# Attention and merges with 128-row contractions, values of two heads in one product, an order mask over 66 keys

## The edit

- The products of the merges (`seen_by_second`, `merge_second`, `seen_by_third`, `merge_third`) contract over all 128 rows, where they contracted over 24, 32 or 64. The operands' further rows are zero: GpSimd clears `m_mem[64:128]` at the start and `inv`, `seen_2`, `seen_3` and rows 96 to 127 of `x_t_blocks` after the window; `merge_mx` is replaced by `seen_2` and `seen_3`.
- The values of two heads are weighed in one product of 128 rows, 128 columns of values and 132 columns of probabilities (two heads side by side), of which ScalarE copies the two wanted 64x66 corners to `fox_o` (`take_weighed`, once for each pair of heads). Before, every head had its own product with 64 columns of values and 96 columns of probabilities, and one copy stood at the end.
- The order mask is added by one product over the last 66 keys instead of two over all 528; keys ahead of the core's prefix are masked through a row (`unseen`) that is added to the key's part of the gate.
- The twelve `keep_warm` products are gone.
- Some waits move: `v_b` is cleared after the eighth head's probabilities are turned instead of the sixth's, `k_d` after the last `merge_second`.

```diff
--- before.py
+++ after.py
@@ -281,7 +281,7 @@
             with ExitStack() as g_rows:
                 g_hl = sb(g_rows, "g_hl", [P, 2 * G_HALF], F32R)
             fq_head = sb(mixing, "fq_head", [P, FOX_HEADS, OWN])
-            ident_r = sb(mixing, "ident_r", [TP, OWN], F32R)
+            ident_r = sb(mixing, "ident_r", [P, OWN], F32R)
             n_hl = sb(mixing, "n_hl", [P, L], F32R)
             sel_r = sb(mixing, "sel_r", [P, SELECTS, P], F32R)
             n_root = sb(mixing, "n_root", [R_GRP, 2 * G_HALF])
@@ -309,15 +309,16 @@
                 tanh_out = sb(window, "tanh_out", [P, L])
             inv_t_wide = sb(mixing, "inv_t", [TP, 2, NT, ITEM])
             x_own = sb(mixing, "x_own", [P, KD, OWN])
-            x_t_blocks = sb(mixing, "x_t_blocks", [TP, 2, SYSTEMS, TB])
-            inv = sb(mixing, "inv", [2 * TB, 2, SYSTEMS, 2 * TB])
-            merge_mx = sb(mixing, "merge_mx", [TP, 2, SYSTEMS // 2 * 2 * TB])
+            x_t_blocks = sb(mixing, "x_t_blocks", [P, 2, SYSTEMS, TB])
+            inv = sb(mixing, "inv", [P, 2, SYSTEMS, 2 * TB])
+            seen_3 = sb(mixing, "seen_3", [P, 2, MERGE * 2 * TB])
             with ExitStack() as attention:
                 neg_max = sb(attention, "neg_max", [OWN, FOX_HEADS])
                 p_sum = sb(attention, "p_sum", [OWN, FOX_HEADS])
                 p_rec = sb(attention, "p_rec", [OWN, FOX_HEADS])
-                prob_t = sb(attention, "prob_t", [TP, 2, NT * OWN + OWN_PAD])
+                prob_t = sb(attention, "prob_t", [P, 2, NT * 2 * OWN])
                 prob = sb(attention, "prob", [OWN, 3, L])
+                seen_2 = sb(attention, "seen_2", [P, 2, MERGE * TB])
             state = sb(mixing, "state", [P, 2, HEADS, DH])
             v_b = sb(mixing, "v_b", [TP, 2, HH, DH])
             k_d = sb(mixing, "k_d", [TP, 2, HH, DH])
@@ -347,12 +348,13 @@
         ps = ctx.enter_context(nc.psum_tensor("ps", [P, 8, 512], F32))
 
 
-        v_tok = v_mem[0:TP, :].rearrange("p (t c) -> p t c", t=NT)
+        v_tok = v_mem[:].rearrange("p (t c) -> p t c", t=NT)
 
         st = [m_mem[0:R_END, i * L:(i + 1) * L] for i in range(4)]
         stat = m_mem[0:S_END, 4 * L:5 * L]
-        f_sum, nf_sum = (m_mem[0:R_GRP, i * L:(i + 1) * L] for i in (5, 6))
-        m_t = m_mem[0:T, :].rearrange("p (h c j t) -> p h c j t", h=2, c=NT, j=HH)
+        f_sum, nf_sum, unseen = (m_mem[0:R_GRP, i * L:(i + 1) * L] for i in (5, 6, 7))
+        m_all = m_mem[:].rearrange("p (h c j t) -> p h c j t", h=2, c=NT, j=HH)
+        m_t = m_all[0:T]
 
         UNIT_PLACES = [ring[:, i, :] for i in range(RING)] + [v_mem[:, :], m_mem[:, :]]
         UNIT_PLACES += [late[:, i, :] for i in range(len(LATE_PLACES))]
@@ -451,8 +453,8 @@
             at = PARAM["q_taps"] + i * HEADS
             return prm[:, at:at + HEADS].unsqueeze(2).broadcast_to([P, HEADS, OWN])
 
-        mask_raw = own_root[0:OWN, :, :].rearrange("p k t -> p (k t)")
-        mask_r = n_hl[0:TP, :]
+        mask_raw = own_root[0:OWN, 0, :]
+        mask_r = n_hl[:, 0:OWN]
 
         LANE_HEADS = slice(HEADS - 2, HEADS)
         lanes = [b[0:LANES, :, :].rearrange("p a t -> p (a t)")[:, 0:TB * TB].rearrange("p (s t) -> p s t", t=TB)
@@ -559,7 +561,7 @@
                     sp.wait_ge(sem("o_raw"), 2)
                 if place == V_PLACE and not LAST_THERE[n]:
 
-                    sp.wait_ge(sem("fox_taken"), 1)
+                    sp.wait_ge(sem("fox_taken"), FOX_BLOCKS)
                 there = UNIT_PLACES[place][:, 0:len(units) * UNIT].rearrange("p (u w) -> p u w", w=UNIT)
                 sp.dma_start(there, w_units[at:at + len(units)].rearrange("u p w -> p u w")
                              ).then_inc(sem(f"w_loaded{place}"), 16)
@@ -573,11 +575,13 @@
         @block.gpsimd
         def _(pool):
             pool.dma_start(prm[:], params).then_inc(sem("params_loaded"), 16)
-            nc.gpsimd.memset(v_tok[64:TP, :, :], 0.0).then_inc(sem("pool_start"), 1)
+            nc.gpsimd.memset(v_tok[64:P, :, :], 0.0).then_inc(sem("pool_start"), 1)
             pool.wait_ge(sem("pool_start"), 1)
             for rows in (n_hl, g_hl):
                 nc.gpsimd.memset(rows[2 * R_GRP:P, :].bitcast(F32), 0.0).then_inc(sem("pool_start"), 1)
             pool.wait_ge(sem("pool_start"), 3)
+            nc.gpsimd.memset(m_mem[2 * TB:P, :], 0.0).then_inc(sem("pool_start"), 1)
+            pool.wait_ge(sem("pool_start"), 4)
             pool.wait_ge(sem(f"x_loaded{X_PARTS - 1}"), 16)
             pool.dma_start(cst[:], consts).then_inc(sem("const_loaded"), 16)
             pool.dma_start(sel_raw[:], selects).then_inc(sem("selects_loaded"), 16)
@@ -614,17 +618,28 @@
                         pool.dma_start(tri_solved[half], lanes[half]).then_inc(sem("tri_stored"), 16)
 
             pool.wait_ge(sem("kv_done"), len(KV))
-            nc.gpsimd.memset(inv[0:TB, :, :, TB:], 0.0).then_inc(sem("inv_zeroed"), 1)
+            nc.gpsimd.memset(inv[:, 0, :, :], 0.0).then_inc(sem("inv_zeroed"), 1)
             pool.wait_ge(sem("inv_zeroed"), 1)
-            nc.gpsimd.memset(inv_t_wide[:], 0.0).then_inc(sem("inv_zeroed"), 1)
-            pool.dma_start(x_own[:], x_t[:, :, O0:]).then_inc(sem("x_own"), 16)
-
+            nc.gpsimd.memset(x_t_blocks[TP:P, :, :, :], 0.0).then_inc(sem("inv_zeroed"), 1)
             pool.wait_ge(sem("inv_zeroed"), 2)
             pool.wait_ge(sem("tri_stored"), 32)
+            nc.gpsimd.memset(seen_2[:], 0.0).then_inc(sem("inv_zeroed"), 1)
+            pool.wait_ge(sem("inv_zeroed"), 3)
+            nc.gpsimd.memset(inv_t_wide[:], 0.0).then_inc(sem("inv_zeroed"), 1)
+            pool.wait_ge(sem("inv_zeroed"), 4)
+            nc.gpsimd.memset(inv[:, 1, :, :], 0.0).then_inc(sem("inv_zeroed"), 1)
+            pool.wait_ge(sem("inv_zeroed"), 5)
+            nc.gpsimd.memset(seen_3[:], 0.0).then_inc(sem("inv_zeroed"), 1)
+            pool.dma_start(x_own[:], x_t[:, :, O0:]).then_inc(sem("x_own"), 16)
+
+            pool.wait_ge(sem("inv_zeroed"), 6)
+
             pool.wait_ge(sem("woven"), 2 * HEADS)
-            for buf in (k_d, resid, u_new, v_b):
+            for buf in (resid, u_new, k_d, v_b):
+                if buf is k_d:
+                    pool.wait_ge(sem("change_second"), len(MERGES))
                 if buf is v_b:
-                    pool.wait_ge(sem("prob_turned"), FOX_HEADS - 2)
+                    pool.wait_ge(sem("prob_turned"), FOX_HEADS)
                 nc.gpsimd.memset(buf[:], 0.0).then_inc(sem("rec_zeroed"), 1)
 
 
@@ -807,8 +822,9 @@
                     o = ps[0:OWN, half, 0:HL]
                     at = slice(half * HL, (half + 1) * HL)
                     nc.tensor.matmul(o, fq_head[:, h, :], fk[:, h // 2, at], start=True, stop=False)
-                    nc.tensor.matmul(o, sel_r[:, h, 0:OWN], nf_hl[:, at], start=False, stop=False)
-                    mm = nc.tensor.matmul(o, ident_r[:], mask_r[:, at], start=False, stop=True)
+                    mm = nc.tensor.matmul(o, sel_r[:, h, 0:OWN], nf_hl[:, at], start=False, stop=half == 0)
+                    if half:
+                        mm = nc.tensor.matmul(o[:, HL - OWN:], ident_r[:], mask_r, start=False, stop=True)
                 mm.then_inc(sem("scored"), 1)
 
             def turn_probs(h):
@@ -820,15 +836,16 @@
                                              const("ident", OWN, OWN))
                 mm.then_inc(sem("prob_turned"), 1)
 
-            def weigh_values(h):
-                pe.wait_ge(sem("prob_t"), h + 1)
-                r0 = FOX_DIM * (h % 2)
-                o = ps[r0:r0 + FOX_DIM, 3, (h // 2) * OWN:(h // 2) * OWN + WIDE]
+            def weigh_values(b):
+
+                pe.wait_ge(sem("prob_t"), 2 * b + 2)
+                if b:
+                    pe.wait_ge(sem("fox_taken"), b)
                 for t in range(NT):
-                    mm = nc.tensor.matmul(o, v_tok[:, t, h * FOX_DIM:(h + 1) * FOX_DIM],
-                                          prob_t[:, h % 2, t * OWN:t * OWN + WIDE], start=(t == 0), stop=(t == NT - 1))
+                    mm = nc.tensor.matmul(ps[:, 3, 0:2 * OWN], v_tok[:, t, b * P:(b + 1) * P],
+                                          prob_t[:, b % 2, t * 2 * OWN:(t + 1) * 2 * OWN], start=(t == 0),
+                                          stop=(t == NT - 1))
                 mm.then_inc(sem("weighed"), 1)
-
 
             pe.wait_ge(SIDE_FREE, SIDE_NO[("fk_norm", FOX_BLOCKS - 1)] + 1)
             wait_taken(pe, len(KV) - 2)
@@ -846,20 +863,22 @@
                 if n >= 2:
                     pe.wait_ge(sem("mx_second"), n - 1)
                 for i, half, q, c, j in systems_of(n):
-                    mm = nc.tensor.matmul(ps[B1, 4 + n % 2, i * TB:(i + 1) * TB], m_t[B0, half, c, j, B1], inv[B0, half, q, B0],
-                                          start=True, stop=True)
+                    mm = nc.tensor.matmul(ps[B1, 4 + n % 2, i * TB:(i + 1) * TB], m_all[:, half, c, j, B1],
+                                          inv[:, half, q, B0], start=True, stop=True)
```

(78 more changed lines are left out.)

## The program it belongs to

```python
# attention: s = q k * scale + F_q - F_k, order mask, softmax, values
s = jnp.einsum('bhqd,bkhd->bhqk', q_blk, kp) * scale
s = s + F_blk[..., :, None] - Fk[:, :, None, :]
mask = (kpos[None, :] <= qpos[:, None]) & key_valid[None, :]
p = jax.nn.softmax(jnp.where(mask, s, NEG_INF), axis=-1)
out = jnp.einsum('bhqk,bkhd->bqhd', p, vp)
# delta rule: A is unit lower triangular, one per head and chunk
M = jnp.einsum('bhncd,bhnsd->bhncs', kb, kc) * decay_strict
A = M + jnp.eye(C)
u_hat = triangular_solve(A, vc * beta, lower=True, unit_diagonal=True)
w = triangular_solve(A, kb * jnp.exp(G), lower=True, unit_diagonal=True)
# then a scan over the chunks with u_hat and w
```

## The kernel as it stood

| | |
|---|---|
| median of 3 runs | 534.09 us (531.45 to 535.15) |
| profiled execution: span of the slowest core | 531.7 us |
| spans of the 8 cores in it | 512.9 to 531.7 us |
| TensorE (PE) busy | 500.9 us, 94% |
| TensorE weight loads (PEld) busy | 476.9 us, 90% |
| VectorE (DVE) busy | 280.6 us, 53% |
| ScalarE (ACT) busy | 170.7 us, 32% |
| GpSimd (POOL) busy | 146.3 us, 28% |
| TensorE's share of the chain that ended last | 84% |

### One profiled run, no edit

One profiled execution on the slowest core, in us unless ns is written; L12 is line 12 of the kernel. 1 busy time (PEld: TensorE's weight loads), 2 busy tenths in 40 slices (PEclk: granted clock), 3 DMA queues, 4 the chain that ended last, 5 costly groups with the idle time before them and its releaser, 6 DMA issues.

```text
span 531.7 us, 10153 instructions; the slowest of 8 cores (512.9 to 531.7 us)
## 1 busy us (share of the span) xinstructions
PE 500.9 (94%) x4280; PEld 476.9 (90%) x4280; DVE 280.6 (53%) x503; ACT 170.7 (32%) x289; POOL 146.3 (28%) x171
## 2 busy tenths in 40 slices
PE   0799999999998999999989999999999999999996
PEld 0589999999997999999977888899999989999984
DVE  3873696585435153345564334289643323337893
ACT  4453544353433523232223223111123020005470
POOL 3533131212289686999460000000000000000000
PEclk9999999999998999999996568699999999999999
DMA  8906344544544346543572000160079996898860
GB/s 246 332 8 163 102 133 120 159 118 117 121 112 108 120 125 195 166 147 95 181 147 79 1 2 2 46 233 1 2 247 340 340 316 261 287 294 269 304 233 20
DMA packets 32186, 83.63 MB, mean 157 GB/s; under 512 B 12091, under 2 KB 12091, under 8 KB 32141
## 3 DMA queue, kind: packets, MB, share of 16 engines
q1 hardware_dynamic: 25904, 79.96, 47.8%
q10 hardware_dynamic: 5693, 1.15, 1.2%
q0 software_dynamic: 544, 1.87, 1.1%
HBM read 81.62 MB, written 1.36 MB: 156 GB/s over the span
## 4 chain that ended last, share of the span: by engine, by line
PE 84%; DVE 8%; ACT 3%; DMA 2%; issue 1%; ACTq 1%; SPq 0%; DVEq 0%
PE ps L638 23%; PE ps L1062 13%; PE ps L694 10%; PE ps L999 7%; PE ps L828 3%; PE ps L926 2%; DMA x_in<-in_x_t 2%; PE ps L953 2%; PE ps L1085 2%; PE ps L809 2%; PE ps L1087 2%; PE ps L881 2%; PE ps L966 2%; PE ps L937 2%; PE ps L872 2%; DVE h L1453 1%
## 5 line engine op out<-in xcount | busy, mean ns | idle before, releaser
L638 PE MATMUL ps<-h_hi,w_hi 128*128 128x268 f32 (+1 forms) x384 | 83.1, 298 | 0.5 <-DVE conv_out L1559 0.3
L587 POOL TENSOR_TENSOR w_lo<-ring,w_hi 128x1024 fp32r<-128x1024 f32 x24 | 57.9, 2415 | 84.9 <-ACT w_hi L1110 84.3
L638 PE MATMUL ps<-h_lo,w_hi 128*128 128x268 f32 (+1 forms) x384 | 79.1, 288 | 0.0
L638 PE MATMUL ps<-h_hi,w_lo 128*128 128x268 f32 (+1 forms) x384 | 79.0, 287 | 0.0
L694 PE MATMUL ps<-h_own,ring 128*128 128x66 f32 (+1 forms) x576 | 68.2, 272 | 0.0
L694 PEld LDWEIGHTS ps<-h_own,ring 128*128 128x128 f32 x576 | 67.4, 192 | 0.0
L638 PEld LDWEIGHTS ps<-h_hi,w_hi 128*128 128x128 f32 x384 | 60.6, 191 | 1.0 <-issue 0.4
L638 PEld LDWEIGHTS ps<-h_lo,w_hi 128*128 128x128 f32 x384 | 60.6, 191 | 0.0
L638 PEld LDWEIGHTS ps<-h_hi,w_lo 128*128 128x128 f32 x384 | 60.5, 190 | 0.0
L1559 DVE SCALAR_TENSOR_TENSOR conv_out<-ps,prm,conv_out 128x528 f32<-128x528 f32 x48 | 36.8, 767 | 35.2 <-ACT conv_out L1172 34.1
L1062 PE MATMUL ps<-h_n,late 128*128 128x96 f32 x256 | 28.9, 275 | 0.0
(11 more groups left out here) (304 smaller groups left out, 956.7 us busy)
## 6 DMA issues: line engine op xcount, KB each, us to landing
ring<-in_w_units SPq DMA_DIRECT2D x86, 512.0 KB, 5.7
late<-in_w_units SPq DMA_DIRECT2D x8, 2048.0 KB, 10.3
m_mem<-in_w_units SPq DMA_DIRECT2D x4, 2048.0 KB, 10.5
v_mem<-in_w_units SPq DMA_DIRECT2D x4, 1536.0 KB, 8.6
x_in<-in_x_t SPq DMA_DIRECT2D x4, 528.0 KB, 7.9
x_t_blocks<-tri_solved SPq DMA_DIRECT2D x6, 96.0 KB, 3.4
sel_raw<-in_selects POOLq DMA_DIRECT2D x1, 512.0 KB, 10.5
small_raw<-in_w_small SPq DMA_DIRECT2D x1, 384.0 KB, 11.8
```

Of the source, the lines that this page charges most:

```text
L587: nc.gpsimd.tensor_tensor(w_lo[:, u % 2, :], ring[:, slot, :], w_hi[:, u % 2, :].bitcast(F32), ALU.subtract).then_inc(sem("w_lo"), 1)
L638: mm = nc.tensor.matmul(out[:, half, :], a(s, k), x[:, k, HALO - halo + half * HL:HALO + (half + 1) * HL], start=start and n == 0, stop=st ...
```

## Timing with the edit

Faster: a run takes 4.2% less time than it did.

The changed kernel takes 509.6 us (median of four runs, 509.0 to 511.3), the kernel before 534.6 in the same set: a ratio of 0.958, 95% interval 0.948 to 0.967.

The account below looks back on a forecast made before the run. The prediction took the loop of attention and merges to be bound by TensorE's clock, without gaps: 534 - 20 (clock) - 7.3 (removed work) + 4 (given back) = 511 us, between 501 and 526 us.

Parts of the forecast that it names:

- The clock, predicted as 20 us: Loop of attention and merges: full rows hold TensorE's clock up for most of it, giving back 20 of at most 25 us.
- The step from "few rows" to "lower clock": Products around the clock's fall used 24 to 64 rows; the recurrence, with 88 to 128, ran at the upper level.
- The removed work, predicted as 7.3 us: TensorE in the loop, upper level: value products save 9.0 to 5.4 us, order mask 1.5, idle products 2.2.
- Given back: an estimate of 4 us: In the loop, TensorE waits for maximum, exponential and copies, and 32-row pairs may no longer overlap: 4 us lost.
- The case with the clock down, predicted as 523 us: If the loop's clock stays down, the removed work alone, nearly doubled, gives about 523 us.
- The strongest way to the other side: Something other than rows decides the clock, low through loop into recurrence: about 541 us; slower by over 1% given 0.05.

## Afterwards

### Why the prediction was right, with one term mis-sized

The forecast was 511 us, and 509.6 was measured, against 534.6 before. The main cause of the gain is TensorE's clock: the merges' products contract over 128 rows instead of 24 to 64, and with that the engine stays at 2.4 GHz in nearly all of the loop of attention and merges, where on the slowest core it had run at 1.2 GHz for much of 60 us. With full rows given to the merges of the kernel before (and the cleared buffers that they need), and nothing else changed, that loop took 40.6 us instead of 61.2 on the slowest core.

- **The clock, predicted as 20 us.** On the slowest core of the profiled execution, span times (1 - granted clock) went from 25.5 to 5.1 us, 20.4 less at most. By the length of the loop the clock cost that core 20.6 us before and 1.4 after, 19.2 less. The medians say the same: of the 25.0 us gained, 5.8 are removed work (below), which leaves 19.2. Putting the old rows back in the merges' products alone cost 15.1 us (524.7), and giving the kernel before the full rows alone brought 15.2 us (530.7 to 515.5), in a set in which the kernel before itself took 3.9 us less than in the set of the result; how much of its clock it loses varies. So the term is worth 15 to 19 us by the set, and the forecast of 20 lies above both. That the cause is the rows and not the larger value products or the smaller work is shown by both, by a kernel with one value product for each head, which took 509.8 us, and by one with 64 rows in every merge, which took 517.8. That it is not how long a product lasts is shown by a kernel with the old rows in the third block's two stages alone: its products last 216 ns instead of 219, and it took 513.3 us, 3.6 more. The added rows are zeros, so rows that change no result hold the clock up as well.
- **The step from "few rows" to "lower clock".** It rested on a comparison of two stages of one trace, the loop with 24 to 64 rows and the recurrence with 88 to 128, which also differ in columns and in length. The comparison was also less clean than it was put: on the slowest core the recurrence began at the lower level (its first 16 instructions took 3.39 us, where 8 take 0.87 us later on). The step held, but the trace of before could not have told rows from those; the experiments did.
- **The Trainium skill's rule.** TensorE: Matmul & The Clock Gate, section "What's actually happening", says that "the default state is throttled, and activity releases the throttle". Under "HAM oscillation — how this bites in real kernels" it explains a fallen clock by gaps in which the engine waits. Read as busy time, that does not fit this case: before the change TensorE was busy in 60.00 of 60 us from 280 to 340 us at a mean clock of 0.63, and the kernel after waits longer ahead of the same stage (1.7 us against 1.2) and keeps its clock, while the one with the old rows put back waits as long and loses it. By gaps alone the change would have brought only what its removed work is worth, 5.8 us; the kernel gained 25.0. Here the measurement decides: the rows that the products contract over matter too, and a busy engine can run at the lower level.
- **The removed work, predicted as 7.3 us.** The parts, at the upper level: eight heads' values of 1.13 us became four pairs of 1.40 (forecast 1.35), 3.4 us; the order mask's two products of 0.12 us became one of 0.03 to 0.04, 1.6 us over eight heads; four groups of idle products of 0.52 to 0.57 us, 2.2 us. Together 7.2. Between the kernels with full rows in the merges, where only this work differs, the time fell by 5.8 us. About 0.4 of the missing 1.4 is visible in the chain: right behind an idle group the transposes took 0.35 us instead of 0.48, twice, and the scores' first product 0.45 instead of 0.59, so the idle products cost less than their own length. Another 0.6, the mask of the first three heads, lies ahead of the loop's first merge, where TensorE then waits as much longer for ScalarE and VectorE (1.3 and 1.7 us against 1.2 and 1.2). The rest is not traced to a line.
- **"Given back: an estimate of 4 us", the term that was mis-sized.** It named two things. Pairs of 32-row products would no longer overlap: 48 records took 0.88 us after and 0.87 before, nothing lost. TensorE would wait for maximum, exponential and copies: it waits 1.7 and 1.3 us at the loop's start, where it had waited 1.2 and 1.2, and 0.4 for `v_b` at its end, and nowhere in between. So some 0.6 to 1.0 us of the 4 came. In the place of the 4 stand the 1.4 us, these waits included, by which the removed work brought less than its parts. Removed work less what was given back was forecast as 7.3 - 4 = 3.3 us and measured as 5.8, and this is why 511 was too high; the clock's term, 20 against 19.2, took a little of it back. That the sum came within 1.4 us is in part luck: the gain was forecast as 23.3 us, and it is 25.0 against the 534.6 of the kernel before in the result's set and 21.1 against the 530.7 of the experiments' set.
- **The case with the clock down, predicted as 523 us.** The kernel with the old rows in its merges and the rest of the change is that case, and it took 524.7 us. The number is near by luck: the forecast took 11 us off 534, the removed work nearly doubled by the lower clock, and against the kernel before in its own set (530.7) it was 6.0 us, between 2 and 12 by the interval, so that the doubling is not shown. The strongest way to the other side, 541 us with the clock low into the recurrence, for which the prediction gave no sum, did not come: the recurrence of that kernel's slowest core begins at 331 us, and its clock was back at 1.00 from 335 to 340.
- **Which core sets the time.** Before, cores lost 6 to 25 us to the clock in the same execution, and the slowest sets the metric. This is why the clock's part of the gain is 15 to 19 us in the metric, while the mean loss of a core fell by 11.7 (15.4 to 3.7). A forecast from an average core would have been too small.

What stays open: whether the idle products did anything for the clock was not tried by themselves. With full rows in the merges, the kernel that keeps them lost 3.2 us a core and the one without them 3.7, which does not tell. What lets the clock fall late in the changed kernel, behind the last merge stages (0.83 from 310 to 320 us on its slowest core), was not tried either. Why the cores of one execution differ is open too: before the change the same instructions took 45.2 us in the loop of one core and 61.2 in that of another, so the rows are not all that decides how much of its clock a core loses. And only merges of 24 to 64, of 64 and of 128 rows were run; what lies between is not known.

### What to carry to other kernels

Read the granted clock beside TensorE's busy share, stretch by stretch and core by core: a stage of many small products can be 100% busy and run at half the clock, and the slowest core pays the most. Where operands have few rows and the clock is down beside them, try clearing the further rows once, on an engine that has time, and contracting over all 128. In this kernel that cost TensorE nothing and was worth 15 us, where removing work from the same loop brought 6.

### What the runs showed of the hardware that was not expected

- Zero rows count. Contracting over 128 rows, of which 64 to 104 are zero, left the clock of the slowest core at 1.00 from 280 to 310 us, where it was 0.52, 0.50 and 0.50 with the same products over the rows with data.
- It is a matter of degree: 24 to 64 rows lost 13.4 us a core, 64 rows 9.6, 128 rows 3.7.
- It does not add up: narrow rows in one half of the stages cost 3.8 or 3.6 us, in both 15.1.
- Not all work slows down in full with the clock. A stage of 24 records with 64 columns went from 1.45 to 2.68 us, a factor of 1.85. The 48 records of 32-row pairs of the kernel before took 0.87 us at 1.00 (325.36 to 326.23 us) and 1.42 at 0.50 (284.19 to 285.61), a factor of 1.6. The Trainium skill's TensorEngine Tiling (Array Packing), section "Key Properties", says that "different tiles can execute LdWeights and Matmul in parallel". The trace agrees: these pairs, with two output tiles in turn, need 18 ns a record (0.87 us for 48), and the stage with a single output tile and the same 32 columns 36 ns (0.87 for 24).
